# First norm of a three-block network taken in two feature halves, with the first half's shift and scale loaded and folded first

## The diff under test

The first norm is computed in two halves of four feature tiles. The conditioning blocks are loaded in the order 0, 2, 1, 3 (first half of shift, first half of scale, then the second halves) through two buffers used twice; x comes after the first of them. A first fold takes blocks 0 and 2, a second one blocks 1 and 3. On TensorE the first four feature tiles' key and value products, block 1, the first-half square of the first four query tiles, and that of the other four (with block 3 and the second fold inside it) run before the second half's keys and values; then come the two second-half squares, with block 4 between them and block 5 after the last. The key and value products move to other PSUM places. Here is the core of the diff; the names of places in PSUM and some helpers are left out.

```diff
+EARLY_ORDER = [0, 2, 1, 3]
...
 
-        EARLY = [ADA[:, :, :, :].rearrange("p h t n -> p (h t) n")] + [
-            RAW[:, s0:s0 + 2, :].rearrange("p s (t n) -> p (s t) n", n=512) for s0 in (0, 2)] + [ADA3[:, :, :]]
+        EARLY = [ADA[:, :, :, :].rearrange("p h t n -> p (h t) n"), ADA3[:, :, :]] * 2
+        HROW = [RAW[:, 3, j * T:j * T + T] for j in range(4)] + [QA[:, j, :] for j in range(4, KT)]
...
@@ -556,18 +558,28 @@
                             sp.dma_start(shifted(to, r, j0, j1).rearrange("p (j t) -> p j t", t=YS_WIDTH),
                                          Y0[of, j0:j1, s:s + YS_WIDTH]).then_inc(ys_in, 16)
 
-            for b in range(len(EARLY)):
+            def early_load(o):
+                b = EARLY_ORDER[o]
                 for h in range(2):
-                    sp.dma_start(EARLY[b][:, 4 * h:4 * h + 4, :],
-                                 ada_src[0][:, 4 * h:4 * h + 4, 512 * b:512 * b + 512]).then_inc(early_landed[b][h], 16)
-                if b == 1:
-                    sp.dma_start(XTOK, a["x"][0].rearrange("(m p) d -> p m d", p=P)).then_inc(x_in, 16)
-            unit_free(U0["qkv_a"], 0)
-            for q in range(2):
-                sp.dma_start(RAW[:, 0, 1024 * q:1024 * q + 1024].rearrange("p (t n) -> p t n", t=4),
+                    if o >= 2:
+                        sp.wait_ge(a_rows, 2 * (o - 2) + h + 1)
+                    sp.dma_start(EARLY[o][:, 4 * h:4 * h + 4, :],
+                                 ada_src[0][:, 4 * h:4 * h + 4, 512 * b:512 * b + 512]).then_inc(early_landed[o][h], 16)
+
+            def load_kv(q):
+                sp.dma_start(RAW[:, 2, 1024 * q:1024 * q + 1024].rearrange("p (t n) -> p t n", t=4),
                              qkv_a_src[:, 4 * q:4 * q + 4, D:D + 256]).then_inc(kv_landed[q], 16)
-            for k in range(3):
-                load_square(U0["qkv_a"], 1 + k, qkv_a_src, 512 * (k // 2), k % 2)
+
+            early_load(0)
+            sp.dma_start(XTOK, a["x"][0].rearrange("(m p) d -> p m d", p=P)).then_inc(x_in, 16)
+            early_load(1)
+            load_kv(0)
+            load_square(U0["qkv_a"], 0, qkv_a_src, 0, 0)
+            early_load(2)
+            load_square(U0["qkv_a"], 1, qkv_a_src, 512, 0)
+            early_load(3)
+            load_kv(1)
+            load_square(U0["qkv_a"], 3, qkv_a_src, 0, 1)
             ada_block(4)
             load_square(U0["qkv_a"], 4, qkv_a_src, 512, 1)
             for k in range(4):
...
             act.wait_ge(t_ready, KT)
+
+            def first_high(j):
+                act.activation(XH[:, j, :], TMP[:, j, :], ACT.Identity, scale=COEF[:, j:j + 1], bias=mod(0, 0, j)).then_inc(hh_ready, 1)
+
+            act.wait_ge(coef_half, 1)
+            for j in range(4):
+                first_high(j)
+            high(U0["qkv_a"], 0)
+            high(U0["qkv_a"], 1)
+            kv_half(1, h_ready)
             act.wait_ge(coef_ready, 1)
-            for j in range(KT):
-                act.activation(XH[:, j, :], TMP[:, j, :], ACT.Identity, scale=COEF[:, j:j + 1], bias=mod(0, 0, j)).then_inc(hh_ready, 1)
-                if j == 1:
-                    kv_half(1, h_ready)
-            for k in range(1, 4):
-                high(U0["qkv_a"], k)
+            for j in range(4, KT):
+                first_high(j)
+            high(U0["qkv_a"], 3)
...
+            def first_rows(h, between):
+                for j in range(4 * h, 4 * h + 5):
+                    if j < 4 * h + 4:
+                        first_row(j)
+                    if j == 4 * h:
+                        between()
+                    if j > 4 * h:
+                        first_low(j - 1)
+
+            base = U0["qkv_a"]
             kv_low(0, kv_high, kv_low_ready)
+            first_bias(0, acc_half)
+            first_coefficients(0, coef_half)
             dve.wait_ge(t_ready, KT)
+            dve.wait_ge(coef_half, 1)
+            first_rows(0, lambda: None)
+            low(base, 0)
+            ada_turn(2)
+            low(base, 1)
+            ada_turn(3)
+            first_bias(1, acc_red)
+            first_coefficients(1, coef_ready)
             dve.wait_ge(coef_ready, 1)
-            for j in range(KT + 1):
-                if j < KT:
-                    first_row(j)
-                if j == 4:
-                    kv_low(1, h_ready, l_ready)
-                if j >= 1:
-                    first_low(j - 1)
+            first_rows(1, lambda: kv_low(1, h_ready, l_ready))
             dve.tensor_scalar(vc("q_norm_a", 0), vc("q_norm_a", 0), SCALE, None, ALU.mult).then_inc(gain_ready, 1)
-            base = U0["qkv_a"]
-            for k in range(1, 4):
-                low(base, k)
+            low(base, 3)
...
+            def first_fold(h, reduced):
+
+                pe.wait_ge(part_ready, 2 * h + 2)
+                if h == 1:
+                    pe.wait_ge(mod_ready, 2)
+                reduce_parts(part_at(2 * h), 2, reduced)
...
@@ -1958,14 +2008,13 @@
             ada_block(0)
             pe.wait_ge(early_rows_in, 16 * row_dmas(EARLY_ROWS))
             turn_rows(EARLY_ROWS)
-            ada_block(1)
             pe.wait_ge(x_in, 16)
             for j in range(KT):
                 for m in range(2):
                     mm = pe.transpose(M[:, j, m * P:(m + 1) * P], XTOK[:, m, j * P:(j + 1) * P], IDENT)
                 if j % 2 == 1:
                     mm.then_inc(x_turned, 1)
-            ada_rows(2, 0)
+            ada_rows(1, 0)
             pe.wait_ge(x_ready, KT)
             for m in range(2):
                 pe.wait_ge(xn_ready, m + 1)
@@ -1974,9 +2023,8 @@
                     if m == 1 and j % 2 == 1:
                         mm.then_inc(xn_turned, 1)
 
-            ada_rows(2, 1)
-            ada_block(3)
-            fold_reduce(0)
+            ada_rows(1, 1)
+            first_fold(0, acc_half)
 
 
             base = U0["qkv_a"]
...
+            def key_value_half(h):
+
+                for kt in range(4 * h, 4 * h + 4):
+                    pe.wait_ge(xin_ready, kt + 1)
+                    for n in range(2):
+                        cols = slice(kt * 256 + n * P, kt * 256 + n * P + P)
+                        mm = three(AUX[:, 4 + n, :], WH[:, 2, cols], WL[:, 2, cols], *operand(kt), kt == 0 and n == 0, kt == KT - 1)
+                if h == 1:
+                    mm.then_inc(w_used, 1)
+
+            def turn_values():
+
+                pe.wait_ge(v_turn, 1)
+                for m in range(2):
+                    mm = pe.transpose(AUX[:, 5, m * P:(m + 1) * P], VTURN[:, m * P:(m + 1) * P], IDENT)
+                mm.then_inc(v_turned, 1)
+
+            def key_mean():
+
+                pe.wait_ge(rest_in, 16)
+                qa_mean(0)
+                turn_values()
+
+            def late_rows():
+
+                pe.wait_ge(late_rows_in, 16 * row_dmas(LATE_ROWS))
+                pe.wait_ge(vc_ready, len(EARLY_ROWS))
+                turn_rows(LATE_ROWS)
+
+            def query_means():
+
+                for i in range(1, 5):
+                    qa_mean(i)
+
+            def keys_swapped():
+
+                pe.wait_ge(misc_in, 48)
+                pe.wait_ge(qa_gain, 1)
+                pe.wait_ge(va_ready, 1)
+                swap_keys()
+
             pe.wait_ge(kv_low_ready, 1)
-            for kt in range(KT):
-                if kt == KT // 2:
-                    pe.wait_ge(l_ready, 1)
-                pe.wait_ge(xin_ready, kt + 1)
-                cols = slice(kt * 256, kt * 256 + P)
-                three(M[:, 0, :], WH[:, 0, cols], WL[:, 0, cols], *operand(kt), kt == 0, kt == KT - 1)
-                cols = slice(kt * 256 + P, kt * 256 + 2 * P)
-                mm = three(M[:, 1, :], WH[:, 0, cols], WL[:, 0, cols], *operand(kt), False, kt == KT - 1)
-            mm.then_inc(w_used, 1)
-
-            pe.wait_ge(misc_in, 48)
+            key_value_half(0)
+            ada_block(2)
             sets = [[(4 + n, n * P) for n in range(4)], [(n, n * P) for n in range(4)]]
-            unit(base, 1, 0, sets[0], range(0, 4), operand, True, False)
-            pe.wait_ge(rest_in, 16)
-            qa_mean(0)
-            pe.wait_ge(late_rows_in, 16 * row_dmas(LATE_ROWS))
-            pe.wait_ge(v_turn, 1)
-            for m in range(2):
-                mm = pe.transpose(M[:, 1, m * P:(m + 1) * P], VTURN[:, m * P:(m + 1) * P], IDENT)
-            mm.then_inc(v_turned, 1)
-            pe.wait_ge(vc_ready, len(EARLY_ROWS))
-            turn_rows(LATE_ROWS)
-            unit(base, 2, 0, sets[0], range(4, 8), operand, False, True,
-                 between=[spread_key_roots, lambda: None, lambda: None])
+            pe.wait_ge(t_ready, KT)
+            unit(base, 0, 0, sets[0], range(0, 4), operand, True, False)
+            unit(base, 1, 0, sets[1], range(0, 4), operand, True, False,
+                 between=[lambda: None, lambda: ada_block(3), lambda: first_fold(1, acc_red)])
+            pe.wait_ge(l_ready, 3)
+            key_value_half(1)
```

(112 more changed lines are left out.)

## What the kernel has to compute

```python
cond = jax.nn.silu(c)
mod = (cond @ ada_w[i] + ada_b[i])[:, None, :]
sh1, sc1, g1, sh2, sc2, g2 = jnp.split(mod, 6, axis=-1)
h = rmsnorm(x, norm1_g[i]) * (1.0 + sc1) + sh1
qkv = h @ w_qkv                      # 16 query heads, 2 key/value heads of 64
q, k, v = jnp.split(qkv, [N_Q_A * HEAD_DIM, (N_Q_A + N_KV_A) * HEAD_DIM], axis=-1)
q = partial_rope(rmsnorm(q, q_gain), positions)
k = partial_rope(rmsnorm(k, k_gain), positions)
...                                  # windowed attention, w_o, norm, feed-forward; two more blocks
```

## Where the time went without the edit

| what | before |
|---|---|
| median time | 977.93 us |
| profiled execution: its time, its span | 976.71 us, 974.7 us |
| TensorE matmul busy | 929.4 us (95%) |
| VectorE busy | 760.5 us (78%) |
| ScalarE busy | 484.8 us (50%) |
| matmul busy in 25 to 35 us of the span | 6.45 of 10 us |
| matmul busy in 40 to 80 us | 39.38 of 40 us |
| matmul busy in 80 to 90 us | 3.84 of 10 us |
| DMA share in 15 to 50 us | 1.05 to 1.07 |

### Profiler output for the unedited kernel

How to read it: one execution, slowest core, us unless ns; L and a number is a source line. 1 busy time by engine, 2 the same in 40 slices (tenths; PEclk the granted TensorE clock), 3 DMA queues, 4 the chain that set the end, 5 groups by cost and what they waited for, 6 DMA issues and landing times.

```text
span 974.7 us, 19441 instructions
## 1 busy us (share of the span) xinstructions
PE 929.4 (95%) x7673; PEld 873.0 (90%) x7673; DVE 760.5 (78%) x1136; ACT 484.8 (50%) x722; POOL 39.5 (4%) x58
## 2 busy tenths in 40 slices
PE   4797789999999999999999999999999999999997
PEld 1684389999999999988999999999988999999997
DVE  2666657998689989687699976999985699985832
ACT  3634666455423366655754543336755665443432
POOL 0400001000000010000100000003000100000001
PEclk9898999999999999999999999999999999999999
DMA  9968644799749968474259892997885359991911
GB/s 332 375 236 291 232 151 152 260 311 330 263 162 362 376 230 313 155 259 130 78 178 328 289 352 73 383 356 252 253 211 173 97 167 334 308 326 64 376 55 65
DMA packets 147474, 234.93 MB, mean 241 GB/s; under 512 B 6747, under 2 KB 78083, under 8 KB 147411
## 3 DMA queue, kind: packets, MB, share of 16 engines
q1 hardware_dynamic: 145296, 230.87, 69.2%
q0 software_dynamic: 1408, 2.62, 0.9%
q10 hardware_dynamic: 706, 0.58, 0.3%
HBM read 230.73 MB, written 1.05 MB: 238 GB/s over the span
## 4 chain that ended last, share of the span: by engine, by line
PE 74%; DVE 12%; DMA 5%; issue 3%; ACT 3%; POOL 1%; SPq 0%; DVEq 0%; ACTq 0%; POOLq 0%
PE M L1723 18%; PE M L1724 18%; PE M L1725 18%; DVE ACC L1079 3%; DVE WL L1062 3%; DMA ADA<-in_ada_w 2%; DMA TMP<-in_x 2%; PE AUX L1882 1%; ACT PR L853 1%; PE M L1741 1%; PE M L1747 1%; PE M L1743 1%; PE AUX L2298 1%; DMA RAW<-in_w_ffn_out 1%; PE AUX L1849 1%
## 5 line engine op out<-in xcount | busy, mean ns | idle before, releaser
L663 ACT ACTIVATE WH<-RAW 128x2048 fp32r<-128x2048 f32 x135 | 257.3, 1913 | 221.7 <-PE M L1725 72.5
L1723 PE MATMUL M<-XH,WH 128*128 128x256 f32 x1264 | 360.9, 286 | 3.8 <-DVE XL L1348 2.8
L1724 PE MATMUL M<-XL,WH 128*128 128x256 f32 x1264 | 358.3, 283 | 0.0
L1725 PE MATMUL M<-XH,WL 128*128 128x256 f32 x1264 | 358.2, 283 | 0.0
L1062 DVE TENSOR_TENSOR WL<-RAW,WH 128x2048 fp32r<-128x2048 f32 x135 | 308.4, 2293 | 40.6 <-ACT WH L663 40.1
L1723 PEld LDWEIGHTS M<-XH,WH 128*128 128x128 f32 x1264 | 243.2, 192 | 6.6 <-issue 6.3
L1724 PEld LDWEIGHTS M<-XL,WH 128*128 128x128 f32 x1264 | 243.2, 192 | 0.1
L1725 PEld LDWEIGHTS M<-XH,WL 128*128 128x128 f32 x1264 | 243.2, 192 | 0.0
L1079 DVE SCALAR_TENSOR_TENSOR ACC<-ADA,COND,ACC 128x512 f32<-128x512 f32 x203 | 152.5, 751 | 7.7 <-DMA ADA<-in_ada_f_w 1.0
L1723 PE MATMUL M<-MH,WH 128*128 (+1 forms) x528 | 150.6, 285 | 2.4 <-DVE WL L1062 1.8
L1724 PE MATMUL M<-ML,WH 128*128 (+1 forms) x528 | 149.4, 283 | 0.0
(11 more groups left out here) (316 smaller groups left out, 1249.0 us busy)
## 6 DMA issues: line engine op xcount, KB each, us to landing
ADA<-in_ada_w SPq DMA_DIRECT2D x68, 1024.0 KB, 6.7
RAW<-in_w_gate SPq DMA_DIRECT2D x44, 512.0 KB, 6.8
RAW<-in_w_up SPq DMA_DIRECT2D x44, 512.0 KB, 7.9
RAW<-in_w_down SPq DMA_DIRECT2D x44, 512.0 KB, 8.0
RAW<-in_w_ffn_in SPq DMA_DIRECT2D x44, 512.0 KB, 7.0
RAW<-in_wqkv_b SPq DMA_DIRECT2D x24, 512.0 KB, 5.7
RAW<-in_w_ffn_out SPq DMA_DIRECT2D x22, 512.0 KB, 7.4
RAW<-in_w_in SPq DMA_DIRECT2D x16, 512.0 KB, 6.5
```

Of the source, the lines that this page charges most:

```text
L663: act.activation(WH[:, s, :], RAW[:, s, :], ACT.Copy).then_inc(h_ready, 1)
L1723: pe.matmul(out_ap, wh, xh, start=start, stop=False, skip_group_check=True)
L1724: pe.matmul(out_ap, wh, xl, start=False, stop=False, skip_group_check=True)
L1725: return pe.matmul(out_ap, wl, xh, start=False, stop=stop, skip_group_check=True)
```

## Measured

Change in run time: +1.3%.

| what | before | after |
|---|---|---|
| median time | 978.18 us (4 runs) | 990.77 us (4 runs) |
| ratio | | 1.0134, 95% interval 1.0113 to 1.0155 |
| span of the profiled execution | 974.7 us | 988.9 us |
| TensorE matmul busy | 929.4 us | 935.6 us |
| first dense product starts (TensorE's timeline) | 36.36 us | 29.58 us |

The change made the kernel slower by 1.34%, 12.6 us between the medians. All of it is there when the first attention scores start, 13.55 us late; the spans of the two profiled executions differ by 14.2 us. Between first product and first scores lay 41.50 us before and 61.83 us after.

A forecast was written before the change was run, and what follows sets the result against it. Up to the first scores, two chains were taken as the bound: token work, and shift/scale sums, fold and application. About 2 us gained, 14 lost, less overlap, put scores 9 us later: 987 us, range 980 to 993.

The forecast's parts named there:

- the first product would start 5.5 to 6 us earlier: Start of the first key/value product: two conditioning blocks needed instead of four, so near 30.5 us instead of 36.36 us.
- the other two early conditioning blocks' 3.8 us of products: Among the dense products: the two other blocks' 3.8 us is not saved, leaving a real head start of about 2 us.
- the second half of the norm would cost waits of 1.5 and 1.7 us: TensorE waits for the second half's fold, rows and low parts: 1.5 us before its keys, 1.7 before the third square.
- the low part of the last square would come about 4 us late: Before the last weight square: VectorE makes its 2.21 us low part only behind key norm and rotary steps, about 4 us.
- the sums of the queries' squares, pushed close behind the key swap: Query sums on TensorE, now close behind the key swap: may add 1 to 2 us.
- 5 to 6 us of block 6's load would be bare: Before the first scores: blocks 5 and 6 share a buffer with nothing between, baring 5 to 6 of 7.08 us load.
- about 14 us of losses would shrink by overlap: Sum up to the first scores: 2 us gained, about 14 lost, less what overlaps, so scores 9 us later.
- nothing behind the scores gives the delay back: After the first attention scores: the 9 us delay stays, with nothing later to recover it.
- the discount: In the sum up to the first scores: the part taken off the 14 us of losses for overlap, some 3 us.

## Looking back

### Why the prediction was right

**The main cause.** The change made the kernel 12.6 us slower (978.18 to 990.77 us) because two waits of TensorE were laid bare by the new order of work, and not because the norm was split. First, the last query weight square needs a low part that VectorE makes. That was left behind the key norm and rotary steps on VectorE, and the spread of the key roots that starts those steps came directly before that square: TensorE waited 4.48 us, and ran the square's first 24 matmuls at half clock. Second, conditioning blocks 5 and 6, which share one buffer, came to stand next to each other, so that block 6's load (7.17 us from the end of block 5) had only block 6's own first half to run under: TensorE waited 4.56 and 0.78 us. With only the high and low parts of that square made right behind those of the square before, the kernel took 984.06 us; with only blocks 4 and 5 moved forward, to before the second half's keys and before the last square, 984.84 us; with both, 976.44 us, against 977.55 us of the kernel before (ratio 0.9983, 0.9966 to 1.0000), while the split stayed. Block 5 put behind the last square in the kernel before, with nothing of the split, gave 983.90 us. The moved blocks also covered 1.81 us of smaller waits that do belong to the split (for the second half's keys and for the third square).

**The account.** The stretch from the first dense product to the first scores grew by 20.33 us (41.50 to 61.83), of which the earlier start gave back 6.78, leaving 13.55. Of the 20.33, the two conditioning blocks and the second fold now inside take 3.88 (1.85, 1.86 and 0.17, from start to start). The waits take 11.88 (1.26, 0.80, 4.48, 4.56, 0.78), against 0.51 before. Half clock takes about 4.6: 24 matmuls of the last square in 5.29 us, where 0.12 us each would be 2.88; block 6's halves in 1.93 and 1.87 us (86.83 and 89.54 us), where they took 1.06 and 0.99 before; and the first 24 dense products, the last of which starts 4.70 us behind the first, 4.27 before. The slow first half of block 6 (0.87 of the 4.6) only stands in place of waiting, since the load of the second half ended at 89.50 us. That leaves some 0.5 us which I haven't assigned.

**Step by step.**

- That the first product would start 5.5 to 6 us earlier: it started 6.78 us earlier (36.36 to 29.58). Slightly too small. The squares of the tokens started at 16.12 us instead of 18.84 and no longer waited for x; the rest came behind that, where the product waited for two conditioning blocks fewer.
- That the other two early conditioning blocks' 3.8 us of products would only move among the dense ones: 3.71 us. Right.
- That the second half of the norm would cost waits of 1.5 and 1.7 us: 1.26 and 0.80 us. Right in place, the second wait half the size forecast. Both ended with a low part from VectorE.
- That the low part of the last square would come about 4 us late, behind the key chain: 4.48 us. Right, and making it early took 6.78 us off the end of that square.
- That the sums of the queries' squares, pushed close behind the key swap, would add 1 to 2 us: they added nothing. From the first of them to the next product it took 2.14 us before (62.58 to 64.72) and 2.15 us after (76.60 to 78.75).
- That 5 to 6 us of block 6's load would be bare: 5.34 us. Right.
- That about 14 us of losses would shrink by overlap, so that the scores come 9 us later: here the sum was off, and they came 13.55 us later. Taken off for overlap were some 3 us. The waits hid little of each other (0.88 us of waiting for the first queries' rotary work lay under block 6's load): with each cause taken away alone the scores came 7.58 and 6.83 us sooner, with both 15.75 us. But the waits themselves were 11.4 us more than before and not 14, so the discount that had no ground made up for terms that were too large. What the sum lacked is the half clock, about 4.6 us by the account above, for which it had no term. Without the discount, 2 gained and 14 lost, it would have come to 990 us, close to the 990.77 measured, and that would have been luck.
- That nothing behind the scores gives the delay back: the scores came 13.55 us late, the spans of the same two executions end 14.2 us apart, the medians 12.6. Right within the spread of the runs.

So the direction and both large waits were right by their mechanism, the 4 us and the 5 to 6 us almost to the number. That the forecast of 987 us missed by only 3.8 us is in part luck, as two errors cancelled.

**The clock.** After the 4.48 us wait TensorE's matmuls of 256 columns follow each other at 0.21 us instead of 0.12 us, with a granted clock of 0.52 in 70 to 75 us (nearly all of it at the lower of two levels, 1.2 and 2.4 GHz). After the waits of 1.26 and 0.80 us the clock stayed at full. The Trainium skill, page "TensorE: Matmul & The Clock Gate", section "What's actually happening", tells the same in general: the array's clock has two levels, 1.2 GHz after idling and 2.4 GHz when busy. Here the trace agrees: the granted clock is 0.50 in 85 to 90 us, behind the wait for block 6, and 1.00 in 75 to 80 us. By rows the slow level cost 2.41 us (5.29 less 2.88 us for 24 matmuls) on top of a wait of 4.48.

### What to carry to other kernels

When work is moved earlier, look at what it used to cover. Two conditioning blocks that share a buffer came to follow each other, the product that had hidden the reload between them was gone, and that order alone cost 6.35 us in the kernel before. In an engine that runs in program order, a part that could be made already stands behind whatever waits above it; ask of each such part who needs it first. Waits of one engine in a row add up; give no discount for overlap unless another engine's row shows what would run under them. And give each long wait of TensorE a second term, for the clock behind it.

### What the runs showed of the hardware that I had not expected

A wait costs more than its length when the clock falls with it: the last square's 4.48 us wait cost 2.41 us more in its first 24 matmuls, and taking it away moved the end of the square by 6.78 us. A long wait isn't the only way to the slow level: in the kernel before with block 5 moved, 17 products from 63.75 us on started 0.21 us apart (granted clock 0.76 in 65 to 70 us) right behind 2.14 us of sixteen small sums of squares, with no wait in the timeline between them; in the kernel before itself the same place ran at 1.00. How long the first dense products stay slow also differs from execution to execution: the first 24 took 4.53 to 5.35 us in the three variants of the changed kernel. The reload of a 2 MB block was the same in all three placements where it was bare: 7.17, 7.12 and 7.07 us from the end of the block before it, in the chains of the changed kernel, of the changed kernel with the low part early, and of the kernel before with block 5 moved.
